# Gate marks of the dense experts: every fourth group scaled on VectorE, two banks evicted at once on ScalarE

## The diff under test

VectorE writes the scaled marks of every fourth group (12 of 48) itself, into a second pair of buffers: 8 operations of 128x128 fp32 that compare and multiply, with two scalars per partition, in place of the one bf16 mark operation of 128x1024. ScalarE leaves out its 8 scaled copies for these groups. ScalarE evicts both banks of a group with one operation of 128x1024, in place of two of 128x512, once both banks are ready. The first dense tile's pairs are turned after 61 steps of the products made ahead (before: 64), and 72 steps (before: 64) are done ahead of the first group, so that 56 in place of 64 are left to fill in. The matmuls, the stores and the rest of the selection stay as they are.

```diff
--- before.py
+++ after.py
@@ -1590,6 +1590,7 @@
         pairs_b = m.sb("pairs_b", [P, ND, P], BF16)
         mark1 = m.sb("mark1", [P, 2, OCT // 2, NK, 2], BF16)
         hot1 = bg.ring[:, 0:2].rearrange("p i (n e) -> p i n e", n=OCT)
+        hot1_direct = bg.ring[:, 2:4].rearrange("p i (n e) -> p i n e", n=OCT)
         hot2 = st.hi[:].rearrange("p s k c -> p (s k c)").rearrange("p (i n e) -> p i n e", i=4, n=OCT)
         stage = [x.rearrange("p (e t) -> p e t", t=WT) for x in (peer[:], st.raw[:].rearrange("p i k c -> p (i k c)"))]
         stored = [m.kept(f"dg_stored{i}") for i in range(2)]
@@ -1613,7 +1614,7 @@
         ahead_out = spare[:, KB * DENSE:(KB + 1) * DENSE]
         ahead_in = [m.sem(f"ah_in{i}") for i in range(2)]
         ahead_ready, ahead_copied, ahead_stored = (m.sem(f"ah_{x}") for x in ("ready", "copied", "stored"))
-        AHEAD_FIRST, AHEAD_OVER = 8, 45
+        AHEAD_FIRST, AHEAD_OVER, TURN_AT = 9, 45, 61
         AHEAD_LEFT = (NAHEAD - AHEAD_FIRST) * KB
 
         def steps_by(o):
@@ -1621,6 +1622,16 @@
 
         group_of = [min(o for o in range(AHEAD_OVER) if steps_by(o) >= (n + 1) * KB) for n in range(AHEAD_FIRST, NAHEAD)]
         GATHERED, DENSE_TILES = 0, (1, 2, 3)
+
+        def is_direct(n):
+            return n % 4 == 3
+
+        def scaled(n):
+
+            return n - n // 4
+
+        def group_of_scaled(m):
+            return m // 3 * 4 + m % 3
 
         order = [(c, t) for c in range(NPC) for t in (1, 2)] + [(c, 3) for c in range(NPC)] + [(c, 0) for c in range(NPC)]
         scored = [(c, t) for c in range(NPC - 1) for t in range(NT)] + [(NPC - 1, t) for t in (1, 2, 3, 0)]
@@ -1749,20 +1760,26 @@
                         last.then_inc(ahead_ready, 1)
                     ahead_steps += 1
 
+            down_ahead(TURN_AT)
+            turn_pairs(0)
             down_ahead(AHEAD_FIRST * KB)
-            turn_pairs(0)
             for i in range(ND):
                 for x in range(QUADS):
                     if x == 2 * NEXT and i + 1 < ND:
                         turn_pairs(i + 1)
                     n = i * QUADS + x
-                    pe.wait_ge(gated, n // 2 + 1)
+                    if is_direct(n // 2):
+                        pe.wait_ge(stamped, n // 2 + 1)
+                        marks1 = hot1_direct[:, n // 8 % 2]
+                    else:
+                        pe.wait_ge(gated, scaled(n // 2) + 1)
+                        marks1 = hot1[:, scaled(n // 2) % 2]
                     if n >= 4:
                         pe.wait_ge(bank_free, n - 3)
                     for k in range(4):
                         o, slot = x // 2, 4 * (x % 2) + k
                         last = pe.matmul(lin[:, n % 4, :].rearrange("p (e t) -> p t e", t=4)[:, k, :], hot2[:, o % 4, slot, :].bitcast(F32),
-                                         hot1[:, o % 2, slot, :], start=True, stop=True, skip_group_check=True)
+                                         marks1[:, slot, :], start=True, stop=True, skip_group_check=True)
                     last.then_inc(bank_ready, 1)
                     if x % 2 == 1:
                         down_ahead(steps_by(n // 2))
@@ -1808,23 +1825,28 @@
 
             def gate(i, r):
                 n = i * OCTS + r
+                if is_direct(n):
+                    return
+                m = scaled(n)
                 act.wait_ge(stamped, n + 1)
-                if n >= 2:
-                    act.wait_ge(bank_ready, 2 * n - 2)
+                if m >= 2:
+                    act.wait_ge(bank_ready, 2 * group_of_scaled(m - 2) + 2)
                 for k in range(OCT):
                     col = OCT * r + k
-                    last = act.activation(hot1[:, r % 2, k, :], mark1[:, r % 2, k // 2, :, k % 2], ACT.Copy,
+                    last = act.activation(hot1[:, m % 2, k, :], mark1[:, m % 2, k // 2, :, k % 2], ACT.Copy,
                                           scale=pairs[:, i, 2, col:col + 1])
                 last.then_inc(gated, 1)
 
             def unload(i, x):
+
                 n, b = i * QUADS + x, x // (WT // 4)
                 s, t0 = b % 2, 4 * (x % (WT // 4))
                 if t0 == 0 and i * PER + b >= 2:
                     act.wait_ge(stored[s], 16 * ((i * PER + b) // 2))
-                act.wait_ge(bank_ready, n + 1)
-                act.activation(stage[s][:, :, t0:t0 + 4], lin[:, n % 4, :].rearrange("p (e t) -> p e t", t=4),
-                               ACT.Copy).then_inc(bank_free, 1)
+                act.wait_ge(bank_ready, n + 2)
+                act.activation(stage[s][:, :, t0:t0 + 8].rearrange("p e (x t) -> p x e t", t=4),
+                               lin[:, n % 4:n % 4 + 2, :].rearrange("p x (e t) -> p x e t", t=4),
+                               ACT.Copy).then_inc(bank_free, 2)
 
             def copy_pairs(i):
                 act.wait_ge(turned, i + 1)
@@ -1847,8 +1869,9 @@
 
             evict_ahead(6)
             soften(0)
+            evict_ahead(TURN_AT // KB)
+            copy_pairs(0)
             evict_ahead(AHEAD_FIRST)
-            copy_pairs(0)
             for i in range(ND):
                 act.wait_ge(copied, i + 1)
                 for r in range(OCTS + 1):
@@ -1860,12 +1883,11 @@
                     if r == NEXT and i + 1 < ND:
                         copy_pairs(i + 1)
                     if r > 0:
-                        unload(i, 2 * r - 2)
                         if i == ND - 1 and r == OCTS:
                             for b in range(2):
                                 act.wait_ge(d_in[b], 16)
                                 act.activation(d_hi[:, b], raw_d[:, b], ACT.Copy).then_inc(d_hid, 1)
-                        unload(i, 2 * r - 1)
+                        unload(i, 2 * r - 2)
                         evict_ahead(AHEAD_FIRST + sum(o < i * OCTS + r - 1 for o in group_of))
 
         @block.vector
@@ -2035,10 +2057,18 @@
                     dve.wait_ge(tables_done, 2)
                 dve.tensor_tensor(hot2[:, r % 4], keys[:].unsqueeze(1).broadcast_to((P, OCT, NK)),
                                   pairs[:, i, 1, OCT * r:OCT * (r + 1)].unsqueeze(2).broadcast_to((P, OCT, NK)), ALU.is_equal)
-                if n >= 2:
-                    dve.wait_ge(gated, n - 1)
+                if is_direct(n):
+                    for k in range(OCT):
+                        col = OCT * r + k
+                        last = dve.tensor_scalar(hot1_direct[:, n // 4 % 2, k, :], keys[:], pairs[:, i, 0, col:col + 1],
+                                                 pairs[:, i, 2, col:col + 1], ALU.is_equal, ALU.mult)
+                    last.then_inc(stamped, 1)
+                    return
+                m = scaled(n)
+                if m >= 2:
+                    dve.wait_ge(gated, m - 1)
                 two = pairs_b[:, i, OCT * r:OCT * (r + 1)].rearrange("p (o j) -> p o j", j=2)
-                last = dve.tensor_tensor(mark1[:, r % 2], keys_b[:].unsqueeze(1).broadcast_to((P, OCT // 2, NK, 2)),
+                last = dve.tensor_tensor(mark1[:, m % 2], keys_b[:].unsqueeze(1).broadcast_to((P, OCT // 2, NK, 2)),
                                          two.unsqueeze(2).broadcast_to((P, OCT // 2, NK, 2)), ALU.is_equal)
                 last.then_inc(stamped, 1)
```

## What the kernel has to compute

```python
def one_block(xb):
    ...
    v1, i1 = lax.top_k(s1, PEER_TOPK)
    v2, i2 = lax.top_k(s2, PEER_TOPK)
    cand = (v1[..., :, None] + v2[..., None, :]).reshape(n, PEER_HEADS, PEER_TOPK * PEER_TOPK)
    top_s, top_c = lax.top_k(cand, PEER_TOPK)
    e1 = jnp.take_along_axis(i1, top_c // PEER_TOPK, axis=-1)
    e2 = jnp.take_along_axis(i2, top_c % PEER_TOPK, axis=-1)
    idx = e1 * PEER_N_KEYS + e2
    g = jax.nn.softmax(top_s, axis=-1).astype(xb.dtype)
    act = jax.nn.gelu(jnp.einsum('nhkd,nd->nhk', e_down[idx], xb))
    return jnp.einsum('nhk,nhkd->nd', g * act, e_up[idx])
```

## Where the time went without the edit

| | before |
|---|---|
| median of 3 runs | 2611.29 us (2611.21 to 2612.2) |
| profiled execution | 2617.35 us |
| its span | 2614.8 us |
| TensorE, busy share of the span | 94% |
| VectorE | 84% |
| ScalarE | 42% |
| GpSimd | 52% |
| mean granted TensorE clock | 0.987 |

### One profiled run, no edit

One profiled execution on the slowest core, in us unless ns is written; L12 is line 12 of the kernel. 1 busy time (PEld: TensorE's weight loads), 2 busy tenths in 40 slices (PEclk: granted clock), 3 DMA queues, 4 the chain that ended last, 5 costly groups with the idle time before them and its releaser, 6 DMA issues.

```text
span 2614.8 us, 38772 instructions
## 1 busy us (share of the span) xinstructions
PE 2452.8 (94%) x13131; PEld 2073.1 (79%) x13131; DVE 2183.5 (84%) x3953; ACT 1098.8 (42%) x1938; POOL 1369.3 (52%) x1054
## 2 busy tenths in 40 slices
PE   7989999899999999999998879999999999999997
PEld 5767888788876778777866667888888888888886
DVE  6355445886779897877899979999999999999999
ACT  4463444333257323343328983333333333343333
POOL 0000000315732554655754447888887877778875
PEclk9999999999999999999999999999999999999999
DMA  6745545457964887877943559999999999999997
GB/s 247 267 136 179 193 144 185 167 196 269 390 247 122 290 327 285 342 263 261 377 144 149 213 217 409 413 393 403 415 415 415 415 413 415 414 412 394 415 414 282
DMA packets 240422, 787.50 MB, mean 301 GB/s; under 512 B 21904, under 2 KB 75328, under 8 KB 219552
## 3 DMA queue, kind: packets, MB, share of 16 engines
q0 software_dynamic: 112288, 408.77, 40.1%
q1 hardware_dynamic: 128000, 377.00, 38.8%
HBM read 728.01 MB, written 57.67 MB: 300 GB/s over the span
## 4 chain that ended last, share of the span: by engine, by line
PE 36%; DVE 24%; issue 20%; ACT 9%; DMA 6%; POOL 4%; POOLq 0%; DVEq 0%; SPq 0%; ACTq 0%
PE lin L245 9%; PE lin L247 9%; PE lin L246 9%; ACT row_ring L1816 3%; DVE Y L2422 3%; DVE w_lo L222 2%; DVE rows L2409 2%; DVE w_raw L2409 2%; DVE row_ring L138 2%; DMA w_raw<-in_up,now 2%; DVE low L2400 2%; DVE low L2389 2%; PE tr L1745 2%; POOL rows L2297 1%; DVE att_nmx L1107 1%
## 5 line engine op out<-in xcount | busy, mean ns | idle before, releaser
L150 POOL DMA_INDIRECT row_ring<-in_down,IDX x256 | 358.2, 1399 | 314.9 <-DVE dots L138 243.0
L222 DVE TENSOR_TENSOR w_lo<-w_raw,w_hi 128x2048 fp32r<-128x2048 f32 x100 | 230.0, 2300 | 230.4 <-ACT w_hi L214 207.2
L245 PE MATMUL lin<-w_hi,T_hi 128*128 128x512 f32 x976 | 389.5, 399 | 16.0 <-DVE w_lo L222 8.0
L247 PE MATMUL lin<-w_hi,T_lo 128*128 128x512 f32 x976 | 388.8, 398 | 0.0
L246 PE MATMUL lin<-w_lo,T_hi 128*128 128x512 f32 x976 | 386.5, 396 | 0.0
L214 ACT ACTIVATE w_hi<-w_raw 128x2048 fp32r<-128x2048 f32 x116 | 222.1, 1915 | 360.5 <-PE lin L247 331.8
L2297 POOL DMA_INDIRECT rows<-in_up,now x192 | 313.1, 1631 | 62.0 <-issue 58.9
L245 PE MATMUL lin<-w_hi,c_hi 128*128 128x512 f32 x768 | 308.4, 402 | 28.8 <-DVE c_lo L2435 28.8
L138 DVE CUSTOM_DVE_ANT_0 row_ring<-row_ring,H 128x1024 f32<-128x1024 f32 x256 | 304.5, 1231 | 28.0 <-DMA row_ring<-in_down,IDX 27.3
L2297 POOL DMA_INDIRECT w_raw<-in_up,now x192 | 282.9, 1474 | 83.6 <-issue 45.3
L246 PE MATMUL lin<-low,c_hi 128*128 128x512 f32 x768 | 306.0, 398 | 0.0
(11 more groups left out here) (297 smaller groups left out, 5276.4 us busy)
## 6 DMA issues: line engine op xcount, KB each, us to landing
w_raw<-in_wall SPq DMA_DIRECT2D x116, 1024.0 KB
row_ring<-in_up SPq DMA_DIRECT2D x128, 512.0 KB
G<-in_downT SPq DMA_DIRECT2D x112, 512.0 KB
wd<-dense_gates SPq DMA_DIRECT2D x32, 768.0 KB
weight_rests<-w_lo SPq DMA_DIRECT2D x16, 1024.0 KB, 4.9
w_lo<-weight_rests SPq DMA_DIRECT2D x16, 1024.0 KB
dense_gates<-peer SPq DMA_DIRECT2D x6, 2048.0 KB, 7.1
dense_gates<-w_raw SPq DMA_DIRECT2D x5, 2048.0 KB, 6.5
```

What stands on the lines that cost most here:

```text
L150: pool.indirect_dma_start(self.ring[:, r % self.K, :], None, self.table, bass.IndirectOffsetOnAxis(ap=self.IDX[:, r:r + 1], axis=0)).then_ ...
L222: dve.tensor_tensor(self.lo[:, h % 2], self.raw[:, h % 2], self.hi[:, h % 2].bitcast(F32), ALU.subtract).then_inc(self.lo_done, 1)
L245: pe.matmul(out, lhs[0], rhs[0], start=start, stop=False, skip_group_check=True)
L247: return pe.matmul(out, lhs[1], rhs[0], start=False, stop=stop, skip_group_check=True)
```

## Timing with the edit

Change in run time: +0.6%.

| | before | after |
|---|---|---|
| median | 2611.25 us (4 runs, 2609.23 to 2612.2) | 2628.07 us (4 runs, 2624.75 to 2629.8) |
| ratio to before | | 1.006, 95% interval 1.0047 to 1.0074 |
| span of the profiled execution | 2614.8 us | 2625.9 us |
| ScalarE, busy over the whole span | 1098.8 us | 1067.9 us |
| VectorE, busy over the whole span | 2183.5 us | 2203.7 us |

The account below looks back on a forecast made before the run. VectorE was taken to bound the stage: its growth, +10.5 us, less 5 us in the tail and 2.7 us of waits, gave about +3 us. The forecast was 2614 us, with a range of 2604 to 2624.

Parts of the forecast that it names:

- What bounds the stage: VectorE, which waited only 2.0 us for ScalarE's buffers, sets the end; ScalarE loses 30 us of copies and has slack.
- The price of the short operations: On VectorE, 96 compare-multiplies of 128x128 at an estimated 0.20 us each: 19 us, perhaps 22 with a second scalar.
- The allowance for a second scalar: In VectorE's 96 short operations, a second scalar perhaps raises their cost from 19 to 22 us.
- What VectorE gives up: 12 first-key marks on VectorE at 0.894 us each, 10.7 us in all.
- The tail: From last mark to last eviction, 8.3 us before: about 5 us come back, as group 47 needs no copies.
- The waits: VectorE's waits, 2.0 us for ScalarE's buffers and 0.7 us at the stage's start, go away.
- The way to the other side: Short operations follow every 0.13 us, VectorE grows 2 us only, kernel about 2606 us; faster by over 0.2% had chance 0.27.

## Afterwards

### Why the prediction failed on the size: VectorE grew by 21 us, not by 9 to 12

The prediction was 2614 us with a range of 2604 to 2624; measured were 2628.07 us.

**The main cause.** In this stage VectorE had no time to spare: from its first hot2 operation to its last mark it was busy for 163.4 of 166.2 us before, and waited for ScalarE's buffers for only 2.0. The change moves work onto it, and the stage grows with it: the same stretch is 185.5 us long after the change, with VectorE busy for 184.7. All first-key marks cost it 42.9 us before and 64.2 us after (96 short operations for 35.9 us, 36 marks for 28.3 us), and the stage went from 174.5 to 188.7 us. With the twelve groups given to VectorE and nothing else, the kernel took 2625.8 us against 2612.1 for the kernel before on the same chip; with everything else of the change and not this, it took 2610.3 us. In the changed kernel, with the eight short operations made into one compare of 128x1024 (the gates of these groups left out), the time fell from 2628.1 to 2614.9 us.

**What bounds the stage: right.** The prediction read from the busy times and from the short waits that VectorE sets the pace, and that the quarter of ScalarE's copies (30 us) is not on the path. ScalarE's busy time in the stage fell from 166.5 to 138.6 us; after the change its copies waited 19.2 us for VectorE's marks, and before 5.7.

**The price of the short operations: too low, and this is the step that failed.** The prediction put the 96 short compare-multiplies at 19 to 22 us, and they took 35.9. There are two reasons.
- The price was read from operations of 128x256 and 128x512 with one scalar per partition, which gave 0.20 us for each of 128x128. With one scalar in each of the short operations the next did follow after 0.195 us; with two, as in the change, it follows after 0.256. Twelve sets of eight that run alone cost 24.6 us at that rate. The allowance for a second scalar, 0.03 us, was half of what it costs.
- The overlap with GpSimd's look-ups was left out for them. The prediction took the marks at their mean in the stage, 0.894 us, which has this cost in it, and the short operations at a time read in another stage. Alone a set of eight shows 2.13 us from first start to last end; four of twelve took 3.8 us and the last 5.6. That is 4 x 1.7 + 3.4 = 10.2 us. With eleven of the twelve groups at places that the look-ups don't meet, all short operations together took 29.1 us and the stage 186.1 us, against 188.7.

**What VectorE gives up: too low, in the other direction.** It was put at 12 x 0.894 = 10.7 us. The marks fell from 42.9 to 28.3 us, by 14.6, since four of the sets took places at which marks had been slow (1.64 in place of 0.69 us) and the last set took that of a mark of 2.41 us. This miss hid a part of the first.

**The tail: right.** The prediction forecast that about 5 us come back between the last mark and the last eviction, as the last group needs no copies. It was 8.3 us before and is 3.2 us after, of which 2.07 us are matmuls and 1.04 us an eviction.

**The waits: right.** VectorE's 2.0 us of waits ahead of its marks and 0.7 us at the start of the stage are gone. The 0.7 us lay ahead of the first hot2 operation, so they are no part of the stage's length as it is measured here.

The sum with the measured terms: consecutive operations overlap by some 0.08 us in the records, so here each is counted from its start to the next one's start. The short operations add 35.0 us, the marks give up 13.3, the hot2 operations 0.5, and the waits 2.0. That is +19.2 us, and the stretch grew by 19.3. With 5.0 us less in the tail it gives +14.2, which is what the stage grew by. The prediction's own sum was +3. The median of the kernel grew by 16.8 us, and its interval of 12 to 19 us holds the stage's 14.2.

**The way to the other side.** The prediction's strongest case for a faster kernel, 2606 us, had the short operations follow one another every 0.13 us. None of the kernels came near it: 0.195 us was the lowest, with one scalar and nothing on GpSimd. By the Trainium skill, "VectorE: DVE Perf Modes", section "The TRN2 errata — SBUF-src ops pay a fixed extra latency per instruction", an operation in SBUF costs 58 cycles and the elements divided by the mode's factor; at 128 elements, the factor of 2 that the page has for such an fp32 operation, and 0.96 GHz that is an estimate of 0.127 us. The same section says that this row comes out below a measured copy. Here the measured 0.195 and 0.256 us decide. The same section says of shape that one large tile pays the fixed part once and many small ones pay it each time. The traces agree: up to the start of the next operation, eight plain compares of 128x128 took 1.56 us, and one compare of 128x1024 took 1.13, though it is another instruction (two tensors in place of a tensor and a scalar).

**VectorE and GpSimd take turns.** The Trainium skill, "SBUF — State Buffer", section "Who interferes with whom", has VectorE and GpSimd share a pair of ports that is locked for a whole instruction. The traces agree, one operation at a time. The longest single short operation here, 1.94 us in the last set, lay beside a single operation of GpSimd of 2.83 us for 1.86 us of it. All 21 short operations that took over 0.4 us ended 0.08 to 0.09 us after a GpSimd operation beside them. It also goes the other way. A GpSimd addition of 128x96 fp32 that starts just behind a VectorE compare of 128x1024 took 3.11 us while a compare, a mark and another compare ran on VectorE, and ended 0.20 us after the last of them. With one more compare of 128x1024 behind them it took 4.25 us, and with the short operations straight behind the first compare only 1.38.

**What stays open.** These turns are read from the traces' times. A kernel without GpSimd's look-ups was not tried, so what the stage would take without them was not measured.

### What to carry to other kernels

When two engines are both full in a stage, relief for one is worth little if the other gets the work: here 28 us came off ScalarE, VectorE got 22 us more, and the stage grew by 14. Ask for each engine how long it waited, and let the one that waited least set the price. Price a new operation from rows with the same number of scalar operands and in the same company: here a second scalar with its multiply made it a third dearer (0.256 against 0.195 us), and GpSimd's work beside it added 10 us to 96 operations. Look also at how the work is cut: a plain compare in eight operations of 128x128 took 1.56 us here, and in one of 128x1024 1.13 us. When many short operations are added up, count each from its start to the next one's start, as their recorded durations overlap.

### What was new about the hardware

- A VectorE compare of 128x128 fp32 follows the next every 0.195 us with one scalar per partition, and every 0.256 us with two and a multiply.
- A set of eight of the latter takes 2.13 us alone and 3.83 us beside GpSimd's three bf16 additions of 128x512, 128x256 and 128x128. Beside the first of these additions a bf16 mark of 128x1024 goes from 0.69 to 1.64 us, and an fp32 compare of 128x1024 from 1.21 to 2.17 us.
- Beside GpSimd's addition of 128x96 fp32, which had started behind a hot2 compare, VectorE's compares kept their 1.22 us. It was the addition that waited: it took 1.38 to 4.25 us, and ended some 0.2 us after the last of the 128x1024 operations that followed each other on VectorE.
- One eviction of 128x1024 from two banks holds ScalarE for 0.90 us up to its next operation, and the two of 128x512 that it replaces for 0.95: joining them saved 0.05 us a group.
